# Border between two transformer blocks: queries, keys, gate tile in place of gate tile, queries, keys, and the gate biases added inside the first projection group

### What is the reference?

```python
h = rmsnorm(x, g[0])
proj = h @ w_in[l]
(mq, mk, mv, mo, mi, mf, dq, dk, dv, rq, rk, rv, rg, gates) = split_in(proj)
qk = jax.nn.silu(causal_dwconv(jnp.concatenate([mq, mk], axis=-1), mlstm_conv[l]))
mq_c, mk_c = jnp.split(qk, 2, axis=-1)
hm = mlstm(mq_c.reshape(...), mk_c.reshape(...), mv.reshape(...),
           mi + mlstm_gate_bias[l, 0],
           mf + mlstm_gate_bias[l, 1])
```

### Which lines change?

The order of the three products at the border becomes queries, keys, gate tile.

- The queries are computed in `features_edge`, in two tiles of 128 columns into B0 and B1 (96 matmuls of 256 tokens); their weights are split where the gate's were, with twice the columns. The keys follow with `features`, into B0 and B1.
- The gate tile is a new function, `gate_features`, behind the keys: 24 matmuls of 512 tokens into bank A3 (what `edge_bank("pre", 1, 3)` gives).
- In `PLAN` the gate chunk goes behind the two others, so that queries and gate share slot 0 and the keys have slot 1. Its load and its two splits are issued after those of the keys.
- VectorE's three gate operations leave the place behind the edge and go into the first projection group (`gate_inputs`), behind the low part of the second product's weights. The second tile of the second product, which is written to A3, waits for them.

```diff
@@ PLAN
-    ("if", 1, 0, 2, 2, 0, 0),
     ("ml0", 2, 0, 4, 0, 0, 2),
+    ("if", 1, 0, 0, 2, 0, 0),
@@ SyncE: the load of the gate chunk is moved from here
-        c0 = BASE["if"][0]
-        g, at = grid(RAW[slot(c0)], KD, P), OFF["gate_if"]
-        load(c0, slot(c0), (g[:, :, 0:GATE_ROWS], w[:, :, at:at + GATE_ROWS]),
-             (g[:, :, GATE_ROWS:P], w[:, :, at + 4:at + 4 + P - GATE_ROWS]))
...
         for which in "qk":
             load_qk("ml", 0, which)
+        c0 = BASE["if"][0]
...
@@ TensorE (features_edge loses its arguments banks and tiles, and always has two tiles)
-        c0, _, rb, n0, _, _ = BASE["if"]
-        features_edge(c0, rb // 2, "pre", pre_done, B[1:], 1)
+        features_edge(QK_AT["ml", 0, "q"], B_USE["ml", 0, "q"], "pre", pre_done)
...
                     if n < 2:
                         pe.wait_ge(a_free[2 * n + x], BASE["ml"][1])
+                        if n and x:
+                            pe.wait_ge(s_("if_dve"), 2)
...
-        head_features("ml", 0, "q")
+        def gate_features():
+
+            c = BASE["if"][0]
+            bank, free, n = edge_bank("pre", 1, 3)
+            wh, wl = grid(WH[slot(c)], KD, P), grid(WL[slot(c)], KD, P)
+            pe.wait_ge(lo_ready, c + 1)
+            pe.wait_ge(free, n + 1)
+            for k in range(KD):
+                r = mm3(bank[:], wh[:, k, :], wl[:, k, :], XH[:, k, :], XL[:, k, :], k == 0, k == KD - 1)
+            r.then_inc(chunk_done, 1)
+
         head_features("ml", 0, "k")
+        gate_features()
         for g in range(len(XP)):
             project(g)
@@ ScalarE
-        split(BASE["if"][0], more=..., halves=(0,))
+        split(QK_AT["ml", 0, "q"], halves=(0,))
         then_root("pre", 1)
         over_root("pre", 1)
-        split(BASE["if"][0], halves=(1,))
+        split(QK_AT["ml", 0, "q"], halves=(1,))
...
-        split(BASE["if"][0] + 1)
+        split(QK_AT["ml", 0, "k"])
...
-        split(QK_AT["ml", 0, "k"])
+        split(BASE["if"][0], more=...)
         sums_high(1, 0)
         act.wait_ge(s_("if_dve"), 1)
         before_conv(0, 0)
@@ VectorE
-        nc.vector.memset(G_0, 0.0).then_inc(b_free[0], 1)
+        then(nc.vector.memset(G_0, 0.0))
...
-        dve.wait_ge(chunk_done, c0 + 1)
-        then(ts(G_I, B[1][0:GATE_ROWS, :], GATEB[0:GATE_ROWS, 0:1], None, ALU.add))
-        ts(G_F, B[1][GATE_ROWS:2 * GATE_ROWS, :], GATEB[0:GATE_ROWS, 1:2], None, ALU.add).then_inc(b_free[1], 1)
-        dve.wait_ge(b_free[1], BASE["if"][2] // 2 + 1)
-        stt(G_T, G_F, -1.0, G_F, ALU.mult, ALU.max).then_inc(s_("if_dve"), 1)
-        split(QK_AT["ml", 0, "k"])
+        split(BASE["if"][0])
...
+        def gate_inputs():
+
+            bank = edge_bank("pre", 1, 3)[0]
+            dve.wait_ge(chunk_done, BASE["if"][0] + 1)
+            then(ts(G_I, bank[0:GATE_ROWS, :], GATEB[0:GATE_ROWS, 0:1], None, ALU.add))
+            then(ts(G_F, bank[GATE_ROWS:2 * GATE_ROWS, :], GATEB[0:GATE_ROWS, 1:2], None, ALU.add))
+            stt(G_T, G_F, -1.0, G_F, ALU.mult, ALU.max).then_inc(s_("if_dve"), 1)
...
             low_both(d + 1, other)
             if g:
                 lower_right(g - 1)
+            else:
+                gate_inputs()
             dve.wait_ge(s_("xp_third"), 16 * g + 16)
             dve.wait_ge(lo_ready, d + 2)
             weight_sum(g, XP_THIRD)
```

More of the change, by code:

```diff
@@ L662, in _ @@
             load_qk("ml", 0, which)
+        c0 = BASE["if"][0]
+        g, at = grid(RAW[slot(c0)], KD, P), OFF["gate_if"]
+        load(c0, slot(c0), (g[:, :, 0:GATE_ROWS], w[:, :, at:at + GATE_ROWS]),
+             (g[:, :, GATE_ROWS:P], w[:, :, at + 4:at + 4 + P - GATE_ROWS]))
         for g in range(len(XP)):
@@ L790, in edge_turn, with features_edge @@
                     r.then_inc(turned, 1)
-        def features_edge(c, use, name, done, banks=B, tiles=2):
-            wh, wl = grid(WH[slot(c)], KD, tiles * P), grid(WL[slot(c)], KD, tiles * P)
+        def features_edge(c, use, name, done):
+            wh, wl = grid(WH[slot(c)], KD, 256), grid(WL[slot(c)], KD, 256)
             pe.wait_ge(lo_ready, c + 1)
@@ L800, in high @@
                 at, cols = slice(256 * half, 256 * half + 256), tok(m)
-                mm(banks[m][:, at], wh[:, k, cols], XH[:, k, at], k == 0, False)
-                mm(banks[m][:, at], wl[:, k, cols], XH[:, k, at], False, False)
+                mm(B[m][:, at], wh[:, k, cols], XH[:, k, at], k == 0, False)
+                mm(B[m][:, at], wl[:, k, cols], XH[:, k, at], False, False)
             def low(half, k, m):
                 at, cols = slice(256 * half, 256 * half + 256), tok(m)
-                return mm(banks[m][:, at], wh[:, k, cols], XL[:, k, at], False, k == KD - 1)
+                return mm(B[m][:, at], wh[:, k, cols], XL[:, k, at], False, k == KD - 1)
             def lows_of_first(ks):
@@ L811, in lows_of_first @@
                     pe.wait_ge(free, n + 1)
-                    for m in range(tiles):
+                    for m in range(2):
                         low(0, k, m)
@@ L830, in features_edge @@
                     r = low(1, k, m)
-                r.then_inc(feat_done if m < tiles - 1 else chunk_done, 1)
+                r.then_inc(feat_done if m == 0 else chunk_done, 1)
         def features(c, s, xh, xl, use):
@@ L1920, in _ @@
         over_root("pre", 0)
-        split(BASE["if"][0], more=16 * (2 + (16 if slot(BASE["if"][0]) == 0 else 0) + 1), halves=(0,))
+        split(QK_AT["ml", 0, "q"], halves=(0,))
         then_root("pre", 1)
         over_root("pre", 1)
-        split(BASE["if"][0], halves=(1,))
+        split(QK_AT["ml", 0, "q"], halves=(1,))
         hi_half("pre", 0, (0, 1), g=NG0)
@@ L1952, in after_conv @@
                 nc.scalar.activation((L_Q[i % 2], L_K)[j][:, m, :], L_ACC, ACT.Silu).then_inc(s_("ml_qk"), 1)
-        split(QK_AT["ml", 0, "k"])
+        split(BASE["if"][0], more=16 * (2 + (16 if slot(BASE["if"][0]) == 0 else 0) + 1))
         sums_high(1, 0)
@@ L2824, in _ @@
         mlp("mlp1", "ln2", "ln3", 3)
-        c0, _, _, _, _, f0 = BASE["if"]
-        nc.vector.memset(G_0, 0.0).then_inc(b_free[0], 1)
+        then(nc.vector.memset(G_0, 0.0))
         then(nc.vector.memset(L_PRE_K0[:, :, 0:3], 0.0))
         nc.vector.memset(L_PRE[:, :, 0:3], 0.0).then_inc(s_("if_dve"), 1)
-        dve.wait_ge(chunk_done, c0 + 1)
-        then(ts(G_I, B[1][0:GATE_ROWS, :], GATEB[0:GATE_ROWS, 0:1], None, ALU.add))
-        ts(G_F, B[1][GATE_ROWS:2 * GATE_ROWS, :], GATEB[0:GATE_ROWS, 1:2], None, ALU.add).then_inc(b_free[1], 1)
-        dve.wait_ge(b_free[1], BASE["if"][2] // 2 + 1)
-        stt(G_T, G_F, -1.0, G_F, ALU.mult, ALU.max).then_inc(s_("if_dve"), 1)
-        split(QK_AT["ml", 0, "k"])
+        split(BASE["if"][0])
         for half in range(2):
```

### What does the profiler show before the change?

How to read it: one execution, slowest core, us unless ns; L and a number is a source line. 1 busy time by engine, 2 the same in 40 slices (tenths; PEclk the granted TensorE clock), 3 DMA queues, 4 the chain that set the end, 5 groups by cost and what they waited for, 6 DMA issues and landing times. The chain is left out here.

```text
span 2332.0 us, 28435 instructions
## 1 busy us (share of the span) xinstructions
PE 2305.0 (99%) x11180; PEld 1905.1 (82%) x11180; DVE 1544.1 (66%) x2296; ACT 1002.6 (43%) x1729; POOL 114.9 (5%) x204
## 2 busy tenths in 40 slices
PE   8999999999999999999999999999999999999998
PEld 8778888888888888887878778887877888888887
DVE  4767877866667876769988876533466545474655
ACT  4434444434544444425446555522246625333332
POOL 3000000000000000000101111101100000000000
PEclk9999999999999999999999999999999999999999
DMA  4123333333202424232566662343421132323232
GB/s 143 43 91 103 131 110 108 114 122 107 75 29 82 134 73 135 90 100 90 161 200 174 212 189 94 123 139 109 154 77 55 57 106 91 109 76 122 72 126 72
DMA packets 181485, 256.52 MB, mean 110 GB/s; under 512 B 12735, under 2 KB 116380, under 8 KB 181104
## 3 DMA queue, kind: packets, MB, share of 16 engines
q1 hardware_dynamic: 165744, 204.29, 27.1%
q0 software_dynamic: 15616, 50.52, 7.1%
HBM read 237.97 MB, written 19.96 MB: 111 GB/s over the span
## 5 line engine op out<-in xcount | busy, mean ns | idle before, releaser
L721 PE MATMUL B<-XH,WH 128*128 128x512 f32 (+1 forms) x1416 | 538.6, 384 | 1.3 <-ACT XH L1672 0.8
L721 PE MATMUL B<-XH,WL 128*128 128x512 f32 (+1 forms) x1416 | 531.1, 379 | 0.0
L721 PE MATMUL B<-XL,WH 128*128 128x512 f32 (+1 forms) x1416 | 518.4, 380 | 4.4 <-DVE XL L2459 4.3
L2303 DVE TENSOR_TENSOR WL<-RAW,WH 128x1024 fp32r<-128x1024 f32 (+4 forms) x318 | 361.5, 1178 | 223.5 <-ACT WH L1615 222.9
L1615 ACT ACTIVATE WH<-RAW 128x1024 fp32r<-128x1024 f32 (+4 forms) x334 | 324.0, 1020 | 334.8 <-PE A L721 178.3
L721 PEld LDWEIGHTS B<-XH,WH 128*128 128x128 f32 x1416 | 266.3, 188 | 62.2 <-issue 9.0
L721 PEld LDWEIGHTS B<-XH,WL 128*128 128x128 f32 x1416 | 266.3, 188 | 50.2
L721 PEld LDWEIGHTS B<-XL,WH 128*128 128x128 f32 x1416 | 258.5, 189 | 53.9 <-DVE XL L2459 6.1
L721 PE MATMUL A<-WH,YH 128*128 128x512 f32 x728 | 285.4, 392 | 1.5 <-DVE WL L2311 1.1
L721 PE MATMUL A<-WH,YL 128*128 128x512 f32 x728 | 283.5, 389 | 0.0
L721 PE MATMUL A<-WL,YH 128*128 128x512 f32 x728 | 283.5, 389 | 0.0
(11 more groups left out here) (416 smaller groups left out, 3513.2 us busy)
## 6 DMA issues: line engine op xcount, KB each, us to landing
RAW<-in_w_in SPq DMA_DIRECT2D x41, 1024.0 KB, 5.1
RAW<-in_mlp_w_up SPq DMA_DIRECT2D x32, 1024.0 KB, 5.2
RAW<-in_mlp_w_down SPq DMA_DIRECT2D x26, 1024.0 KB, 5.1
RAW<-in_w_ffn_in SPq DMA_DIRECT2D x22, 1024.0 KB, 4.8
projected<-Y POOLq DMA_DIRECT2D x28, 512.0 KB, 5.2
RAW<-in_w_in SPq DMA_DIRECT2D x16, 512.0 KB, 4.5
RAW<-in_w_ffn_out SPq DMA_DIRECT2D x8, 1024.0 KB, 5.2
ar<-in_w_in SPq DMA_DIRECT2D x7, 1024.0 KB, 8.4
```

The costliest lines, as they stand in the source:

```text
L721: return nc.tensor.matmul(dst, l, r, start=first, stop=last)
L2303: x = tt(WL[s][:, part], RAW[s][:, part], f32(WH[s][:, part]), ALU.subtract)
```

### What were the times without the change?

| | us |
|---|---|
| median of 3 runs | 2331.28 |
| the runs | 2329.12, 2331.65, 2331.28 |
| the profiled execution's own time | 2333.79 |
| its span, first to last instruction | 2332.0 |
| TensorE busy in it | 2305.0 |
| VectorE busy | 1544.1 |
| ScalarE busy | 1002.6 |

### What was expected?

It took TensorE's products and VectorE's row of low parts and sums as both nearly binding from the border to the third product; their steps gave +9.5 on 2331.28, 2340.8 us, range 2336.8 to 2344.5.

### Did it help?

Run time stayed within half a per cent, up by 0.48%.

The changed kernel takes 2342.23 us (median of 5 runs, 2340.47 to 2343.81), the kernel before 2331.06 in the same comparison: 11.2 us more, ratio 1.0048 with a 95% interval of 1.0038 to 1.0059 (8.9 to 13.8 us). The forecast was 2340.8 us, +9.5 on a median of 2331.28. The profiled execution took 2340.47 us, its span is 2338.7.

The account below looks back on a forecast made before the run.

Parts of the forecast that it names:

- The edge: Border between the blocks: TensorE's gap shrinks from 3.63 to 2.1 us, queries end at 1080.05, the wider edge gains 3.0 us.
- I take it as full: TensorE's clock in the edge's 2.1 us gap: stays full, since the gap is shorter than 2.65 us.
- Rival 1: Clock falls again in the edge's gap or before the third product: another 2.9 us, +12.4, 2343.7 us; chance 0.16.
- The added wait: Between queries and keys: TensorE stands still 7.5 us until ScalarE empties B0; keys start at 1087.6.
- The clock behind the wait: At the keys: the clock falls in the 7.5 us wait and costs 2.9 us, bounds 0 and 2.9.
- Rival 4: Clock loses less than 2.9 us after the long wait: down to +6.6, 2337.9 us; counted within the forecast's 0.71.
- VectorE: Its row from the first projection weights' low part (1102.7) to the third product (1120.3), including 2.15 us of gate operations.
- The third product: Third product of the first projection group: starts at 1120.3 instead of 1110.78, after TensorE waits 2.5 us for VectorE.
- just under 2.65: The 2.5 us wait before the third product: shorter than the 2.65 us after which the clock had fallen.
- All follows it in the same distances: Past the third product nothing more is lost or won, so +9.5 us stays to the end.
- Rival 2: The wait before the keys does not bind; third product starts where it did: +0.0 to +2.9, 2331.3 to 2334.2 us; chance 0.11.
- Rival 3: Idle time at the border comes back whole, gap of 3.63 and clock's 2.9: -6.5, 2324.8 us; chance 0.02.

Follow-up runs that it names:

- filled edge: Kernel before, with 29 extra matmuls of 256 columns, result unused, in its 3.63 us gap at the border: 2330.83 us, ratio 0.9998.
- copy first: Changed kernel, with ScalarE copying B0 and B1 out before the high part of the first sum, not behind it: 2334.36 us, ratio 1.0018.
- filled wait: Changed kernel, with 31 extra matmuls of 512 columns, result unused, on TensorE between queries and keys: 2339.19 us, ratio 1.0035.
- copy later: Changed kernel, with ScalarE's copy of B0 and B1 moved behind the high part of the second sum: 2344.67 us, ratio 1.0058.

### Why was the prediction right?

The forecast was the likeliest case and it came, with 1.4 us on top (2342.2 against 2340.8; as differences 11.2 against 9.5). The mechanism, a wait for the banks B0 and B1 that goes on into VectorE's row, was right. That the sum came so close is in part luck, since its wrong terms cancel. Step by step:

- **The edge.** Gap 2.1 forecast, 2.09 measured, but the text's own terms, 3.63 - 1.9 + 0.6, give 2.3: the first `XL` came 0.4 us later than before and not 0.6 (6.08 against 5.71 by distance). "I take it as full", said of the clock in it, is the step that failed: it rested on one fall at 2.65 us. The clock fell in this gap in 7 of 9 executions, for 1.0 us. Rival 1 had this case, at 2.9 us, three times too much. The 2.9 itself was half of the time at half clock in the kernel before, as if TensorE had had work for all of it; the filled edge shows that 0.66 of it counted there.
- **The added wait.** 7.5 forecast, 7.45 measured, keys at 25.1 by distance (1087.6 - 1062.53) and 25.02 measured. Its chain was tested by three edits, and the wait moved with each as the chain says.
- **The clock behind the wait.** 2.9 forecast, 1.8 to 2.0 measured in three executions. The 2.9 came from a fall at a border where TensorE was at half clock for 5.8 us; here it was back after 4.2. Rival 4, put within the forecast, was right on this term.
- **VectorE.** Idle 9 us forecast, 8.61 measured. From the low part of the projection weights to the third product 17.6 forecast, 17.25 measured. The three gate operations count in full, 2.15, as forecast: 1.59 less of them made the wait 1.57 shorter.
- **The third product.** 57.8 by distance forecast (1120.3 - 1062.53), 56.65 and 57.54 measured. Its wait was 2.19, not 2.5, and the clock fell in it or not: rival 1 in small, 1.56 us, again one that the text had put aside as "just under 2.65". The wait of 2.97 us in which it stayed up shows that 2.65 was no limit from the other side either.
- **What follows it.** "All follows it in the same distances" was a little too simple: behind the fall the fourth product stands at 63.8 against 53.8 before, +10.0, while the whole distance from the edge's first product to the end of the span has grown by 8.7 us (2338.7 - 1060.53 against 2332.0 - 1062.53).
- **The range.** By the text's own terms its ends are +5.6 and +13.4, where it has +5.5 and +13.2; nothing hangs on that.

The misses have both signs: the clock's 0.9 and the chain's 0.4 too much, the two short gaps' 1.0 and 1.56 left out. Their sum can't be told from the measured difference, whose own interval is 8.9 to 13.8 us. One thing stays open, what is lost or won behind the third product. From there to the end of the span it is 1221.2 us in the profiled execution of the kernel before and 1219.0 with its edge filled, 1221.5 in that of the changed kernel (1.56 of it the clock's fall) and 1218.2 when it ran again. No clock falls between, except in the last 5 us. A part is in two of TensorE's waits for VectorE's low parts, some 200 and 240 us further on: 0.87 and 0.87 us in the kernel before, 0.28 and 0.20 in the changed kernel's second profile, 0.85 and 0.85 in its first. So they differ between executions of one kernel; why, and where the rest lies, is not shown.

Rival 2 (the wait doesn't bind) was refuted in the changed kernel and built as an experiment: with the copy first 2334.4 us came out of it, where it gave 2331.3 to 2334.2. A wait of 1.90 us was left in that kernel, and in the third product's gap the clock fell, as the rival had allowed for a wait there. Rival 3's price was -6.5; no kernel came near it, and the clock's 2.9 in it was not there to be regained.

### What carries over to other kernels?

When a bank is filled earlier, look at who empties it and what stands ahead of that in its own engine's queue: here the products moved 3 us forward, and a copy of 0.6 us that stood two places too late took 7.45 back. When a weight tile shares its slot with another, moving the product moves the copy of the weights that take the slot next as well: the first projection weights now had to wait for the keys, and VectorE's row, which was nearly binding, with them. Small operations that are moved within an engine's list belong behind, not ahead of, what the critical engine waits for.

### What did the runs show of the hardware?

- TensorE's granted clock fell in or behind gaps of 2.09 us (in 7 of 9 executions) and 2.19 to 2.20 (in 5 of 7), of the same code at the same place in one execution and not in another. It stayed up in a gap of 2.97 us (1 of 1) and in those of 1.90 (4 of 4). The time of one fall isn't a threshold: it fell 2.65 us after TensorE had stopped in the earlier trace rows, about 4.9 us after in the changed kernel's long wait, and in the kernel with the filled wait 1.2 to 1.7 us after TensorE had begun the third product, behind a gap of 2.19.
- What a fall costs depends on what TensorE has to do meanwhile, and on how long it works at half clock before it is back (4.2 us behind the changed kernel's long wait, 5.5 in "copy later"). At the edge, where it waits for other engines anyway, it cost 0.66 us (one tile, gap of 3.63) and 1.0 (two tiles, gap of 2.09); ahead of dense 512-column products 1.56 behind a gap of 2.19, 1.8 to 2.0 behind 7.45 and 2.57 behind 10.03.
- Executions of code that is identical up to the border reach it at 1060.5 to 1063.2 us on their own scale. Times of day in two profiles can't be compared before this is taken off.
